# Reordering VectorE work in the FFNs and in the last retention heads of a two-layer decoder step

### Which function is being tuned?

```python
def rmsnorm(x, g):
    xf = x.astype(F32)
    y = xf * lax.rsqrt(jnp.mean(xf * xf, axis=-1, keepdims=True) + EPS)
    return (y * g.astype(F32)).astype(x.dtype)

def swiglu(x, w_in, w_out):
    a, b = jnp.split(x @ w_in, 2, axis=-1)
    return (jax.nn.silu(a) * b) @ w_out
...
    for i in range(DEPTH):
        x = x + 0.5 * swiglu(rmsnorm(x, norm_ffn1[i]), ffn1_w_in[i], ffn1_w_out[i])
        h = rmsnorm(x, norm_mix[i])
        # m = mixer_hgrn2_gla(h, ...) for even i, mixer_retention(h, ...) for odd i
        x = x + m
        x = x + 0.5 * swiglu(rmsnorm(x, norm_ffn2[i]), ffn2_w_in[i], ffn2_w_out[i])
        gate = jax.nn.sigmoid(rmsnorm(x, norm_ple[i]) @ ple_w_gate[i])
        x = x + gate * (p[i] @ ple_w_proj[i])
    return rmsnorm(x, norm_final), ...
```

### What was edited?

In the FFNs, VectorE's low parts of x go ahead of a head split, block pieces of the first two pairs go into later cycles, and the order of the out units' adds to x at the beginning of a group is new. In the third FFN (norm 4) the first two head units are crossed on TensorE, and what GpSimd did of the norm's sum and split at the end of the ple phase goes to VectorE. In the retention, a scaling and the sums of squares stand ahead of splits.

```diff
@@ -1090,14 +1090,54 @@
             unit(n, u, xin, NB, before=lambda k: pe.wait_ge(S("xl_made"), count("xl_made", NB * norm + k + 1)),
                  between=between)
 
+        def crossed_units(norm, n, u):
+
+            def part(v, k, weights):
+                w = slice(k * P, k * P + P)
+                for j, (wt, x_) in enumerate(((wh, xh), (wh, xl), (wl, xh))):
+                    if j in weights:
+                        for a in range(2):
+                            last = nc.tensor.matmul(
+                                ps[:, 2 * (u + v).mod(2) + a, 0:TH], lhsT=wt[:, (n + v).mod(2), w],
+                                rhs=x_[:, k, a * TH:(a + 1) * TH],
+                                start=(k == 0 and j == 0), stop=(k == NB - 1 and j == 2))
+                return last
+
+            low = lambda k: pe.wait_ge(S("xl_made"), count("xl_made", NB * norm + k + 1))
+            pe.wait_ge(S("lo_made"), count("lo_made", n + 1))
+            pe.wait_ge(S(f"taken{u.mod(2)}"), count(f"taken{u.mod(2)}", u.div(2)))
+            for k in range(5):
+                low(k)
+                part(0, k, (0, 1, 2))
+            pe.wait_ge(S("hi_made"), count("hi_made", n + 2))
+            pe.wait_ge(S(f"taken{(u + 1).mod(2)}"), count(f"taken{(u + 1).mod(2)}", (u + 1).div(2)))
+            for k in range(6):
+                low(k)
+                part(1, k, (0, 1))
+            for k in range(5, NB):
+                low(k)
+                if k == 6:
+                    norm_sum(norm)
+                last = part(0, k, (0, 1, 2))
+            last.then_inc(S("unit"), 1)
+            for k in range(6, NB):
+                part(1, k, (0, 1))
+            pe.wait_ge(S("lo_made"), count("lo_made", n + 2))
+            for k in range(NB):
+                last = part(1, k, (2,))
+            last.then_inc(S("unit"), 1)
+
         pe.wait_ge(S("ones"), count("ones", 1))
         for ph_ in phases:
             n, u, norm = Lin(ph_["n"]), Lin(ph_["u"]), ph_["norm"]
             if ph_["kind"] == "ffn":
                 j0, units = ph_["j"], ph_["units"]
 
-                first_unit(norm, n, u, quarter=3 if norm in (0, 4) else 2)
-                for k in range(1, HEAD):
+                if norm == 4:
+                    crossed_units(norm, n, u)
+                else:
+                    first_unit(norm, n, u, quarter=2 if norm else 3)
+                for k in range(2 if norm == 4 else 1, HEAD):
                     unit(n + k, u + k, xin, NB)
                 n, u = n + (HEAD + 2 * N_UNITS), u + HEAD
                 for c in range(N_UNITS + 1):
@@ -1468,6 +1508,9 @@
                     blocks_high(2, "b1")
                 if new and new.kind == "in":
                     snapshot(new, snap_a[:, :], 1, "out2", new.v)
+                if c == 1:
+                    for what in ("t1", "b2", "t234"):
+                        blocks_high(2, what)
                 if old and old.kind == "in":
                     silu(old, 1)
                 if c == N_UNITS:
@@ -1509,9 +1552,6 @@
                     silu(old, 0)
                 if ahead:
                     lift(ahead, 6)
-                if c == 0:
-                    for what in ("t1", "b2", "t234"):
-                        blocks_high(2, what)
                 if closes(old) and old.j < 3 * PART:
                     blocks_high(old.j - 1, "t2")
             plain_high(NTILE - 1)
@@ -2131,24 +2171,24 @@
             x_normed(1)
             x_low(0, 0)
             head_scaled(fa, 2)
+            x_low(0, 1)
             split(n + 4)
-            x_low(0, 1)
             x_normed(2)
             x_low(1, 0)
             head_scaled(fb, 3)
+            x_low(1, 1)
             split(n + 5)
             head_gated(1)
-            x_low(1, 1)
             x_normed(3)
             x_low(2, 0)
             head_scaled(fa, 4)
+            x_low(2, 1)
             split(n + 6)
-            x_low(2, 1)
             x_low(3, 0)
             head_scaled(fb, 5)
+            x_low(3, 1)
             split(n + 7)
             head_gated(2)
-            x_low(3, 1)
             head_scaled(fa, 6)
             low(w, 1)
             low(w, 5)
@@ -2157,39 +2197,39 @@
             head_scaled(fb, 7)
             head_gated(3)
             low(w, 6)
-            blocks_low(0, "t234")
-            blocks_low(2, "b1")
             for c in range(N_UNITS + 1):
                 new, old, older, ahead = stage(units, c)
                 steps = pairs_at(units, c)
-                if new and new.kind == "out" and closes(old):
+                group_begins = new and new.kind == "out" and old.kind == "in"
+                if group_begins:
                     add_half(new, 1, 0, 1)
+                out_first = new and new.kind == "out" and older and older.kind == "in"
                 if old:
                     if c > 2:
                         first_sum(old)
+                    if out_first and not group_begins:
+                        add_half(new, 1, 0, 1)
                     low(old, 3)
                     if c == 1:
                         second_sum(old)
                 if older and older.kind == "in" and not closes(older):
                     gated_a(older)
-                if new and new.kind == "out" and not closes(old) and not opens(units, c):
+                if c == 2:
+                    for what in ("t1", "b2"):
+                        blocks_low(2, what)
+                if new and new.kind == "out" and not group_begins and not out_first:
                     add_half(new, 1, 0, 1)
                 if old and closes(older):
                     second_sum(old)
                 if new:
-                    if opens(units, c):
-                        add_half(new, 1, 0, 1)
                     low(new, 2)
                 if closes(older):
                     for j, _, _ in steps:
                         blocks_low(j, "b2")
                 if old and not closes(older) and c > 1:
                     second_sum(old)
-                if c == 1:
+                if c == 2:
                     blocks_low(2, "t234")
-                if closes(older):
-                    for j, _, _ in steps:
-                        blocks_low(j, "t34")
                 if c == N_UNITS:
                     split(n + (HEAD + 2 * N_UNITS))
                 if not closes(older) and c > 1:
@@ -2202,6 +2242,9 @@
                             hidden_sum(j, 4)
                 if ahead:
                     low(ahead, 1)
+                if c == 0:
+                    blocks_low(0, "t234")
+                    blocks_low(2, "b1")
                 if new:
                     if new.kind == "out":
                         add_half(new, 5, 1, 0)
@@ -2239,9 +2282,6 @@
                     first_sum(new)
                     low(new, 4)
                     low(ahead, 6)
-                    if c == 0:
-                        for what in ("t1", "b2"):
-                            blocks_low(2, what)
                     continue
                 if not closes(older):
                     for j, first, second in steps:
@@ -2256,6 +2296,9 @@
                     add_half(new, 6, 0, 0)
                 if old and steps:
                     last_of_sums(old)
+                if closes(older):
+                    for j, _, _ in steps:
+                        blocks_low(j, "t34")
                 if ahead:
                     low(ahead, 5)
                 if old and not steps:
@@ -2336,8 +2379,8 @@
             tail[3]()
             if projected:
                 scaled(rv[:, 0, :], u + 2)
+                scaled(rv[:, 1, :], u + 3)
                 split(n + 5)
-                scaled(rv[:, 1, :], u + 3)
                 return
             if norm_steps is None:
                 rotate_first(u, rz, rq, 1)
@@ -2404,18 +2447,17 @@
                                                    in1=two(ro[:, vb, :]), op0=ALU.mult, op1=ALU.add)\
                         .then_inc(S("rcent"), 1)
 
+            def squares_added(k, a, b, made):
+                dve.wait_ge(S("rsq"), count("rsq", R(made, 4)))
+                if k == 2:
+                    dve.wait_ge(S("ro_sum"), count("ro_sum", R(5, 6)))
+                nc.vector.tensor_tensor(rsquares[a], rsquares[a], rsquares[b], ALU.add).then_inc(S("ro_sum"), 1)
+
             def gated():
 
-                def squares_added(k, a, b, made):
-                    dve.wait_ge(S("rsq"), count("rsq", R(made, 4)))
-                    if k == 2:
-                        dve.wait_ge(S("ro_sum"), count("ro_sum", R(5, 6)))
-                    nc.vector.tensor_tensor(rsquares[a], rsquares[a], rsquares[b], ALU.add).then_inc(S("ro_sum"), 1)
-
-                squares_added(0, 0, 1, 2)
                 dve.wait_ge(S("rgate"), count("rgate", R(4, 4)))
                 for vb in range(4):
-                    if vb == 1:
+                    if vb == 1 and not last_head:
                         squares_added(1, 2, 3, 4)
```

(26 more changed lines are left out.)

### Where does the old version spend its time?

How to read it: one execution, slowest core, us unless ns; L and a number is a source line. 1 busy time by engine, 2 the same in 40 slices (tenths; PEclk the granted TensorE clock), 3 DMA queues, 4 the chain that set the end, 5 groups by cost and what they waited for, 6 DMA issues and landing times.

```text
span 2691.5 us, 51468 instructions
## 1 busy us (share of the span) xinstructions
PE 2623.7 (97%) x19038; PEld 2504.2 (93%) x19038; DVE 1793.0 (67%) x2817; ACT 1336.4 (50%) x2376; POOL 1396.0 (52%) x1503
## 2 busy tenths in 40 slices
PE   7999999999999999999999999999999999999997
PEld 7999999999889999999999999797988789999996
DVE  7878865654547787757878865262636267787755
ACT  6565655332246566555665654232223246566553
POOL 4777743542317778713777754130304035878722
PEclk9999999999999999999999999999999999999998
DMA  3223222121122323232233234242424322323231
GB/s 132 90 88 106 92 91 92 57 88 50 56 64 80 101 90 94 93 103 72 72 106 94 85 105 157 83 170 79 144 101 144 117 101 74 98 86 104 89 103 51
DMA packets 109048, 255.76 MB, mean 95 GB/s; under 512 B 12496, under 2 KB 37216, under 8 KB 108800
## 3 DMA queue, kind: packets, MB, share of 16 engines
q1 hardware_dynamic: 96192, 206.73, 24.5%
q0 software_dynamic: 12608, 45.75, 4.6%
HBM read 227.65 MB, written 24.77 MB: 94 GB/s over the span
## 4 chain that ended last, share of the span: by engine, by line
PE 87%; DVE 7%; ACT 3%; issue 3%; DVEq 0%; ACTq 0%
PE ps L1055 41%; PE ps L621 19%; PE ps L599 15%; PE ps L712 2%; PE ps L915 1%; PE ps L979 1%; ACT wh L1188 1%; PE ps L923 1%; DVE wl L1769 1%; DVE ff_hidden_sums L2116 1%; DVE ff_x_low L1992 1%; PE ps L900 1%; DVE ff_x_sums L1984 1%; PE ps L795 1%; PE ps L943 1%
## 5 line engine op out<-in xcount | busy, mean ns | idle before, releaser
L2013 DVE TENSOR_TENSOR wl<-ps,wh 128x512 fp32r<-128x512 f32 (+1 forms) x480 | 303.5, 632 | 132.5 <-ACT ps L1370 62.9
L1769 DVE TENSOR_TENSOR wl<-raw,wh 128x1024 fp32r<-128x1024 f32 x167 | 227.8, 1364 | 202.9 <-ACT wh L1188 196.8
L1055 PE MATMUL ps<-ff_x_high,wh 128*128 128x288 f32 x1152 | 339.2, 294 | 3.6 <-DVE wl L2013 3.6
L1055 PE MATMUL ps<-ff_x_low,wh 128*128 128x288 f32 x1152 | 339.9, 295 | 0.0
L1055 PE MATMUL ps<-ff_x_high,wl 128*128 128x288 f32 x1152 | 339.1, 294 | 0.0
L1188 ACT ACTIVATE wh<-raw 128x1024 fp32r<-128x1024 f32 x168 | 177.3, 1055 | 308.9 <-PE ps L599 157.9
L1370 ACT ACTIVATE ps<-ff_w_sums 128x512 f32<-128x512 f32 (+1 forms) x352 | 190.9, 551 | 264.1 <-POOL ff_w_sums L2782 262.0
L621 PE MATMUL ps<-xh,wh 128*128 128x288 f32 x1248 | 295.1, 318 | 16.2 <-DVE wl L1769 11.3
L2013 DVE TENSOR_TENSOR ff_more_low<-ps,ff_more_high 128x512 fp32r<-128x512 f32 (+1 forms) x348 | 219.1, 630 | 77.6 <-POOL ff_more_high L2758 60.2
L621 PE MATMUL ps<-xh,wl 128*128 128x288 f32 x1248 | 269.1, 297 | 0.0
L621 PE MATMUL ps<-xl,wh 128*128 128x288 f32 x1248 | 268.2, 297 | 0.0
(11 more groups left out here) (403 smaller groups left out, 7333.2 us busy)
## 6 DMA issues: line engine op xcount, KB each, us to landing
raw<-in_w SPq DMA_DIRECT2D x169, 512.0 KB, 3.5
raw<-in_w SPq DMA_DIRECT2D x288, 256.0 KB, 2.6
raw<-in_w SPq DMA_DIRECT2D x192, 192.0 KB, 2.4
rS<-in_s_ret POOLq DMA_DIRECT2D x28, 512.0 KB, 7.3
out_ret_s<-rS POOLq DMA_DIRECT2D x28, 512.0 KB, 3.8
x<-in_xT SPq DMA_DIRECT2D x8, 288.0 KB, 6.1
out_yT<-x SPq DMA_DIRECT2D x8, 288.0 KB, 2.5
S<-in_s_hgrn POOLq DMA_DIRECT2D x4, 512.0 KB, 3.9
```

The source lines that it names most:

```text
L1055: last = nc.tensor.matmul(bank(w, q), lhsT=slot(w, q, wt)[:, t], rhs=rhs, start=(k == 0 and (wt, r) == (0, 0) and q in (1, 5, 2)), stop=(k ...
L1769: nc.vector.tensor_tensor(wl[:, n.mod(2), :], raw[:, n.mod(NRAW), :], wh[:, n.mod(2), :], ALU.subtract)\
L2013: nc.vector.tensor_tensor(slot(w, q, 1)[:, c], src[:, c], slot(w, q, 0)[:, c], ALU.subtract)\
```

### What were the times without the change?

| what | value |
|---|---|
| median of three runs | 2694.04 us (2693.13 to 2700.48) |
| the profiled execution | 2693.27 us, span 2691.5 us |
| TensorE (PE) busy | 2623.7 us, 97% |
| VectorE (DVE) busy | 1793.0 us, 67% |
| ScalarE (ACT) busy | 1336.4 us, 50% |
| GpSimd (POOL) busy | 1396.0 us, 52% |
| granted TensorE clock, mean | 0.992 |

### Faster or slower?

Faster: a run takes 0.76% less time than it did.

The changed kernel took 2675.99 us in the median (2674.79 to 2677.76), against 2693.59 us for the kernel before in the same comparison: a ratio of 0.9924, with a 95% interval of 0.9908 to 0.9941. The profiled execution took 2677.76 us, with a span of 2675.9 us.

A forecast was written before the change was run, and what follows sets the result against it. The prediction took TensorE, busy 97% of the span, as the bound, with gains limited to its waits: 6.4 + 3.6 + 4.0 + 3.7 + 3.0 = 20.7 us, less 5, leaving about 15 us, or 2679 us, between 2672 and 2689.

The forecast's parts named there:

- product 1 of the out units taken first: First out unit of each group: VectorE taking product 1 out of the bank first ends nearly all of 6.4 us waits.
- less 5 that come back: Estimated 5 us loss: VectorE stands at a group's first cycle until product 1 is done; second pair's pieces press the third.
- split of the first paired unit, ahead of block pieces: First paired unit in each FFN: weight split now ahead of two block pieces ends 3.6 us of waits, 0.9 per FFN.
- retention's sums and scaling ahead of splits: Last retention head: variance product's 3.0 us and projection's 1.0 us waits go, as inputs are made before a split.
- crossing at the head of the third FFN: Third FFN's head: crossing the first two units fills 3.7 us of waits for low parts of x with possible products.
- low parts of x ahead of head splits: Head stage: the 1.34 us low part fills VectorE's 1.52 us hole before a split; 3 of 6.4 us waits credited.
- The way to the other side: All twelve out groups: VectorE's standing makes splits late, each losing some 2 us; about 2700 us; chance of slower 0.06.

### Why was the prediction right?

The prediction put the time at 2679 us, 15 us below the 2694.04 us of the kernel before; 2675.99 us was measured, 17.6 us below the kernel before in the same comparison. The main cause is the one it named: TensorE bounds the kernel, its work did not change (2623.7 us busy before, 2623.1 after), and the time by which it stood idle fell from 67.8 to 52.8 us, because VectorE's values came before TensorE asked for them. The profiled executions lie 15.5 us apart; the other 2.1 us of the 17.6 are spread between executions, and no wait explains them.

The terms of the forecast, and what the waits of TensorE gave, in us:

| term | forecast | measured |
|---|---|---|
| product 1 of the out units taken first | 6.4, less 5 that come back | 0.1 (6.4 before; 3.4 + 2.9 after) |
| split of the first paired unit, ahead of block pieces | 3.6 | 3.6 |
| retention's sums and scaling ahead of splits | 4.0 | 4.0 |
| crossing at the head of the third FFN | 3.7 | 3.3 (0.4 for a high part is new) |
| low parts of x ahead of head splits | 3.0 | 4.1 (6.4 to 2.3) |
| sum | 15.7 | 15.1 |

Six further kernels were the changed one with a single part put back. TensorE's idle time in them, against the changed kernel's 52.8 us:

| put back alone | idle us | change |
|---|---|---|
| the adds to x at the beginning of a group | 59.5 | +6.7 |
| the low parts of x behind the head splits | 58.1 | +5.3 |
| the retention's sums and scaling behind the splits | 55.5 | +2.7 |
| GpSimd's sums of squares and split | 55.0 | +2.2 |
| TensorE's order of the first two units | 53.3 | +0.5 |
| the second pair's block pieces | 50.0 | -2.8 |

They add up to 14.6 us, near the 15.0 us by which the idle time fell. That the sum fits so well is partly luck: some of these parts act on the same waits, the first pair's late block pieces and the later place of another block piece (t34) were never put back, and TensorE's wait at the kernel's start, which no part touches, alone ran from 10.5 to 11.9 us in these profiles. So the row of 0.5 us cannot be told from no change. By the ratios, only the adds (0.9960 to 0.9979) and the low parts (0.9945 to 0.9973) have intervals apart from the changed kernel's 0.9908 to 0.9941; for the other four the waits carry the argument.

Point by point:

- **Taking product 1 of the out units first would end nearly all of 6.4 us of waits. This was mis-sized.** The waits went to 3.4 us, and a new one of 2.9 us for a hidden product just ahead of the first out unit appeared beside them, so this place kept 6.3 us. The second and third groups of out units went to zero as forecast; the first group of each FFN did not.
- **5 us would come back, because VectorE stands at product 1 and because the second pair's pieces press on the third cycle.** The size was near the 6.3 us that stayed, and of the two reasons only the second is shown. With the second pair's block pieces put back into their earlier cycles and the adds left at their new place, both waits vanished; with the adds put back and the pieces left late, the adds' waits rose to 11.5 us and the new wait stayed at 3.0. So the pieces, which take VectorE 3.76 us of the third cycle, and not the standing, made VectorE late; in the third FFN's first group it was not idle at all ahead of the add. The pieces' new place is a loss of 2.8 us of idle time within this kernel, smaller than the 6.3 us of waits that it causes, because their old place makes ScalarE 0.8 us late for a copy in each FFN. The loss rests on one profile of each kernel, as the ratios' intervals overlap.
- **The first paired unit's 3.6 us would go: right.** They are gone, and came back in none of the six kernels, also not with the second pair's pieces in their old cycles. What is left as the reason is the later place of the first pair's pieces; no run put these back alone.
- **4.0 us in the retention would go: right by the waits.** 3.0 and twice 0.5 us became zero, and came back whole when the retention's order was put back; the idle time then rose by 2.7 us, as other, smaller waits shrank.
- **3 us of head split waits would go, as the low part of x fills VectorE's hole: the mechanism was right, the size small.** The waits for whole splits fell by 4.1 us (6.4 to 2.3, of which 2.1 lie outside the FFNs), and 4.9 us came back when the low parts were put behind the splits again, with the hole of 1.51 us.
- **Crossing two head units, that is, issuing products of the second unit between those of the first, would fill 3.7 us of waits for low parts of x: the size was right, the mechanism was half of it.** The prediction overlooked that the three low parts for which TensorE waited were slow because GpSimd ran beside them: 5.54 us before, 2.27 after its work had gone to VectorE, and also 2.27 for three more in the kernel before at a time when GpSimd was idle. With that work moved but the units not crossed, TensorE waited 1.42 us; with the units crossed but the work left on GpSimd, it waited 0.42 us for a high part and 2.50 us for the norm's sum; with both, 0.68 us. That the size came out in spite of this is partly luck. The SBUF page of the Trainium skill ("SBUF — State Buffer", Who interferes with whom) says that only the port pair shared by GpSimd and VectorE causes contention between engines in SBUF, and that it is an exclusive lock. The traces agree that the two engines wait for each other: beside three GpSimd instructions the low parts lost 5.54 - 2.27 = 3.27 us. Their times fit a lock, too, without proving it: the first took its 0.81 us, and TensorE went on behind the second at 1252.24 us, 0.67 us after GpSimd's split had ended (1251.57).
- **The way to the other side, that VectorE becomes late in all twelve groups of out units and the time is about 2700 us, did not come.** It was late in four of them, one in each FFN, each with two waits of less than 1 us.

What stays open: the medians of the kernels with one part put back lie further from the changed kernel's than their idle times do (2683.34 - 2675.99 = 7.35 us against 2.7 us with the retention put back). In three of the six profiles TensorE's busy time was 3.2 to 3.8 us longer, at a mean granted clock of 0.991 instead of 0.993; what sets that was not tried.

### What carries over to other kernels?

When one engine is 97% busy, list its waits and the instruction that ends each: their sum bounds what a reordering can bring (here the listed waits fell by 15.4 us, from 50.4 to 35.0, and the idle time by 15.0), and each is attacked by finding what the releasing engine did just before. Work that is moved away from one wait has to land in a cycle with room for it: here three block pieces of 3.76 us together, moved into a later cycle, kept 6.3 us of waits alive where moving the adds should have ended 6.4. And before a slow instruction is hidden behind other work, look at what runs beside it.

### What was not expected of the hardware?

Three low parts of x took 2.27 us on VectorE alone and 5.54 to 5.58 us while GpSimd worked on a split and two sums of squares; those took GpSimd 2.73 to 2.76 and 3.80 to 3.81 us, and VectorE, behind its low parts, 1.22 and 1.61 us. So moving work off GpSimd made both the work and its neighbour faster. Between the profiled executions of these kernels, which have the same 19038 matmuls, TensorE's busy time went from 2620.0 us at a mean granted clock of 0.993 to 2626.9 at 0.991, which is as much as most of the parts studied here are worth.
